# ConvFFN norm's row from two rounded diagonals, inside the second third of the first value unit

## The chip, the cores and the metric

The kernel runs on one core of a Trainium2 chip, in one launch. The metric is the device time in microseconds (us), taken as the median of a few executions. The core's engines are TensorE (PE in the profile, its weight loads PEld), VectorE (DVE), ScalarE (ACT), GpSimd (POOL) and SyncE (SP, which issues most DMAs). Each engine works through its own instructions in order and waits on semaphores for the others.

## The reference

One step of a streaming encoder layer for 1024 prompt rows and 64 sample rows of width 1024. What matters here is the second half, the ConvFFN:

```python
h = rms_norm(x, norm2_g)            # x * rsqrt(mean(x*x, -1) + 1e-6) * g
f_gate, f_val = jnp.split(h @ w_up, 2, axis=-1)      # 2 x 2816 columns
f_gate, new_f = causal_dwconv(f_gate, st_f, dw_f)    # 3 taps, per channel
x = x + (jax.nn.silu(f_gate) * f_val) @ w_down
```

Everything is fp32. Before it come a norm, an input projection, two mixers (one with a layer norm) and their merge through w_o; after it a final norm.

## The kernel before

Activations lie with channels on the partitions and the 1092 = 4 + 1024 + 64 time columns (W) along the free axis, in three thirds of 364. A product of full precision is made of three rounded (fp32r) ones: each operand is split into a high part, rounded by ScalarE, and a low part, the rest, which VectorE subtracts. `products` (L462 on) issues high x high, high x low and low x high, one matmul each. A **unit** is one block of 128 output channels: for each third, 8 tiles of 128 input channels, 3 matmuls each, so 24 matmuls a third and 72 a unit. Units of even number write PSUM banks X, odd ones banks Y; a third pair of banks, S, serves for small things. Per unit, SyncE loads the weights, ScalarE rounds them (`split_hi`), VectorE subtracts (`split_lo`, then semaphore wlo_done), and TensorE waits for wlo_done and for its banks to be emptied (x_out, y_out).

The ConvFFN's units are numbered from N_F, four to a group: N_F gate channels, N_F+1 value channels, N_F+2 and N_F+3 the same for the next 128 channels. N_F+4 is the first unit of the next group. The ConvFFN's norm isn't applied to its input: h_hi and h_lo hold x times the gain, and the factor of each time column, rsqrt of its mean square, is multiplied in behind the units, from a row rb2 that is the same on all partitions. The row is made while the first units run:

- `rms_columns`, behind unit N_F: nine fp32 matmuls with one column of ones sum the squares (L597), one column of factors per 128 time columns.
- `moments` (VectorE, L1259), then GpSimd's power -0.5 into r9 (L447), 128x9.
- `diagonals` (VectorE, L1263): the identity times r9, nine diagonal blocks side by side, 128x1152, fp32, in diag (part of xr).
- `rms_row(0)`, behind the first third of N_F+1: two fp32 matmuls of 512 columns, stationary operand a 128x128 tile of ones (L579), which put column sums, the row, on every partition. `rms_row(1)` is the last 128 columns (L581), in the second third of N_F+1 in front of its tile k = 3; it writes a bank that the first copy has to have left.
- `copy_row` (ScalarE, L885), twice: S to rb2, 1024 and 68 columns.
- Then VectorE starts group 0 (`ffn_group`): gate (L1356, times rb2), the split of N_F+2, state, taps, silu on ScalarE (L987), the factor again (L1390), value (L1395), sums and splits for the down product (L1414 to L1419, L1074), the gate, taps and split of the next channels, and with it the low weights of N_F+4. VectorE's order is that of the code.

The first ones come from a GpSimd memset (L420) at the start, next to ScalarE's warming activation (L783). The layer norm in the middle makes two rows by the same `row_of`, which stay as they are.

Of the kernel before, what the change touches and what calls it, by code (L numbers as in the profile page):

```python
# [5 lines left out]
F32 = mybir.dt.float32  # L6
# [4 lines left out]
P = 128  # L11
# [3 lines left out]
def streaming_encoder(nc: bass.Bass, ins, outs):  # L15
# [103 lines left out]
    def place(name, shape, dtype, offset=None):  # L119
        size = 4  # L120
        for s in shape[1:]:
            size *= s
        if offset is None:
            offset = at[0]
            at[0] += -(-size // 64) * 64
            assert at[0] <= nc.sbuf_usable_end
        return nc.alloc_sbuf_tensor_at(name, shape, dtype, offset=offset), offset
# [4 lines left out]

    cols, _ = place("cols", [P, NC], F32)
    ident, _ = place("ident", [P, P], F32)
    ones, _ = place("ones", [P, P], F32)
    state, _ = place("state", [P, 2 * H * (KB + KF) + 2 * HA * KA], F32)
    state_rows, _ = place("state_rows", [P, 4, P], F32)
    stats, _ = place("stats", [P, 64], F32)
# [7 lines left out]
    w_lo, w_lo_at = place("w_lo", [P, 2, KD * P], F32R)  # L146
    t0, _ = place("t0", [P, W], F32)
    t1, _ = place("t1", [P, W], F32)
    xr, _ = place("xr", [P, 3 * D], F32)

    U_AT = KD * W - KA * UW
    u_in = mid[:, U_AT:].rearrange("p (c n) -> p c n", c=KA)
# [64 lines left out]
    ss, ms, rs = stats[:, 0:NT], stats[:, NT:2 * NT], stats[:, 2 * NT:3 * NT]  # L217
    m9, r9 = stats[:, 3 * NT:4 * NT], stats[:, 4 * NT:5 * NT]
    half = stats[:, 5 * NT:6 * NT]
    ST_B = 2 * HA * KA  # L220
    ST_F = ST_B + 2 * H * KB

# [8 lines left out]
    with ExitStack() as ctx:  # L231
# [4 lines left out]
        def sem(name):  # L236
            return ctx.enter_context(nc.semaphore(name))
# [17 lines left out]
        hhi_done, hlo_done = sem("hhi_done"), sem("hlo_done")  # L255
        qhi_done, qlo_done = sem("qhi_done"), sem("qlo_done")

        const_done, mean_done, rs_done, pads_done = sem("const_done"), sem("mean_done"), sem("rs_done"), sem("pads_done")

        warm = sem("warm")  # L260
        ss_done, sq_done, silu_done, state_done = sem("ss_done"), sem("sq_done"), sem("silu_done"), sem("state_done")

        xhat_done, hist_done, u_part, tap_done = sem("xhat_done"), sem("hist_done"), sem("u_part"), sem("tap_done")
        b_step, ln_step, prod_done, stat_step = sem("b_step"), sem("ln_step"), sem("prod_done"), sem("stat_step")
        f_step, y_done = sem("f_step"), sem("y_done")


        wo_part, added_part = sem("wo_part"), sem("added_part")
# [144 lines left out]
        @block.gpsimd  # L413
        def _(pool):
            pool.memset(ident[:, :], 0.0).then_inc(const_done, 1)
            pool.wait_ge(const_done, 1)
            pool.affine_select(out=ident[:, :], in_=ident[:, :], compare_op=ALU.not_equal, fill=1.0, base=0,
                               pattern=[[-1, P]], channel_multiplier=1).then_inc(const_done, 1)
            pool.memset(half, -0.5).then_inc(const_done, 1)
            pool.memset(ones[:, :], 1.0).then_inc(const_done, 1)  # L420
            for part in (h_hi, h_lo):
                pool.memset(part[:, :, 0:P0].bitcast(F32), 0.0).then_inc(const_done, 1)
            for part in (q_hi, q_lo):
                pool.memset(part[:, :, 0:P0].bitcast(F32), 0.0).then_inc(const_done, 1)
            pool.memset(u_in[:, :, 0:HA - P0], 0.0).then_inc(const_done, 1)

            def rms_of_rows(t, rows, base):
                pool.wait_ge(ss_done, base + t + 1)
                pool.tensor_scalar(ms[0:rows, t:t + 1], ss[0:rows, t:t + 1], 1.0 / D, RMS_EPS,
                                   ALU.mult, ALU.add).then_inc(mean_done, 1)  # L430
                pool.wait_ge(mean_done, base + t + 1)
                pool.tensor_tensor(rs[0:rows, t:t + 1], ms[0:rows, t:t + 1], half[0:rows, 0:1],
                                   ALU.pow).then_inc(rs_done, 1)

            for t, (_, _, rows, _) in enumerate(TILES):
                rms_of_rows(t, rows, 0)

            pool.wait_ge(b_step, B_STEPS * KB)
            pool.memset(e_b[:, CVW:SW], 0.0).then_inc(pads_done, 1)
            pool.wait_ge(s_out, S_VAR + 1)  # L440
            pool.tensor_tensor(r9, m9, half, ALU.pow).then_inc(rs_done, 1)
            pool.wait_ge(qlo_done, KB + 2 * KA)
            pool.memset(stream[:, :, 0:P0], 0.0).then_inc(pads_done, 1)
            pool.wait_ge(s_full, S_XT + NT - SKIP)
            pool.memset(sq2, 0.0).then_inc(stat_step, 1)
            pool.wait_ge(s_out, S_MS + 1)
            pool.tensor_tensor(r9, m9, half, ALU.pow).then_inc(rs_done, 1)  # L447
            pool.wait_ge(hlo_done, KD)
            pool.memset(sum7[:, :, :], 0.0).then_inc(sums_zero, 1)
            pool.wait_ge(silu_done, KA + 2)  # L450
            for total in (sum1, sum6):
                pool.memset(total[:, :, :], 0.0).then_inc(sums_zero, 1)
            for t, (_, _, rows, _) in enumerate(TILES):
                pool.wait_ge(ss_done, NT + t + 1)
                pool.tensor_scalar(ms[0:rows, t:t + 1], ss[0:rows, t:t + 1], 1.0 / D, RMS_EPS,
                                   ALU.mult, ALU.add).then_inc(mean_done, 1)
                pool.wait_ge(mean_done, NT + t + 1)
                pool.tensor_tensor(rs[0:rows, t:t + 1], ms[0:rows, t:t + 1], half[0:rows, 0:1],
                                   ALU.pow).then_inc(rs_done, 1)
# [3 lines left out]
        def _(pe):  # L463
# [110 lines left out]
            def row_of(src, part):  # L574
# [7 lines left out]
                    last.then_inc(s_full, 1)  # L582
                return run

            def mean_row(part):
                def run():
                    if part == 0:
                        pe.wait_ge(ln_step, 3)
                        pe.wait_ge(pads_done, 1)
                    pe.wait_ge(s_out, S_MEAN + part)  # L590
                    row_of(e_b, part)()
                return run
# [82 lines left out]
            def rms_row(part):  # L675
                def run():
                    if part == 0:
                        pe.wait_ge(stat_step, KD + 2)
                    pe.wait_ge(s_out, S_R2 + part)
                    row_of(diag, part)()  # L680
                return run

            unit(N_F, 0, 0, x_out, X_F0, KD, h_hi, h_lo, (None, None, rms_columns), before=ffn_in, w_low=wf_lo)
            unit(N_F + 1, 0, 0, y_out, Y_F0, KD, h_hi, h_lo, (rms_row(0),), w_low=wf_lo,
                 before=lambda c: (lambda k: rms_row(1)() if k == 3 else None) if c == 1 else None)
            unit(N_F + 2, 0, 0, x_out, X_F0 + 1, KD, h_hi, h_lo, w_low=wf_lo)
            unit(N_F + 3, 0, 0, y_out, Y_F0 + 1, KD, h_hi, h_lo, w_low=wf_lo)

# [91 lines left out]
        def _(act):  # L780
# [22 lines left out]
                act.activation(h_hi[:, :, c0:c0 + rows], input_banks(t, rows), ACT.Copy).then_inc(hhi_done, 1)  # L803


            square_rows(0)
            square_rows(1)
            input_hi(0)
# [263 lines left out]
        def _(dve):  # L1072
# [184 lines left out]
            def moments(use, n, eps):  # L1257
                dve.wait_ge(s_full, use + 1 - SKIP)
                dve.tensor_scalar(m9, S[:, 0, 0:NT], 1.0 / n, eps, ALU.mult, ALU.add).then_inc(s_out, 1)  # L1259

            def diagonals(done, count):
                dve.wait_ge(rs_done, count)
                dve.tensor_tensor(diag.rearrange("p (t n) -> p t n", t=NT),  # L1263
                                  ident[:, :].rearrange("p (a n) -> p a n", a=1).to_broadcast([P, NT, P]),
                                  r9.rearrange("p (t a) -> p t a", a=1).to_broadcast([P, NT, P]),
                                  ALU.mult).then_inc(done, 1)

            moments(S_VAR, DA, LN_EPS)
            split_lo(N_P1 + 4, 4, i)
# [78 lines left out]
            split_lo(N_WO + 3, 2, i, lo=wf_lo)  # L1348
            add_squares(i, 1)
            moments(S_MS, D, RMS_EPS)  # L1350
            diagonals(stat_step, NT + 2)


            def gate(f, n):
# [232 lines left out]
```

## Time and profile before

| | us |
|---|---|
| median of 3 runs | 1446.57 |
| lowest and highest | 1446.32, 1447.23 |
| the profiled execution, its time | 1446.53 |
| its span | 1444.4 |
| TensorE matmuls busy | 1422.8 |
| TensorE weight loads busy | 1409.0 |
| VectorE busy | 1004.2 |
| ScalarE busy | 348.8 |

The span runs from the first to the last instruction of the profiled execution; the time holds 2.1 us around it. Matmul records overlap their neighbours, so what one costs is read from the distance between starts, not from its duration. Times in the rows count from the start of the span.

### The profile page before, as it was taken

What the parts mean: (1) busy time and instruction counts of PE and PEld (TensorE: products, weight loads), DVE (VectorE), ACT (ScalarE), POOL (GpSimd) and SP (SyncE); (2) the same over time, 40 slices, a digit from 0 to 9 for tenths busy, and PEclk for the clock granted to TensorE, in tenths of its full rate; (3) what the DMA queues carried; (4) which work ended last, traced back from release to release, by engine and by line L of the source; (5) the groups of instructions that cost most, each with busy time, mean ns of one, the idle gap of its engine ahead of it and who ended that gap; (6) DMA issues with size and microseconds to landing.
All of it is one profiled execution on the core that took longest, in us unless ns stands there. A gap on an engine that the chain in (4) does not pass through costs nothing.

```text
span 1444.4 us, 22332 instructions
## 1 busy us (share of the span) xinstructions
PE 1422.8 (99%) x8978; PEld 1409.0 (98%) x8978; DVE 1004.2 (70%) x1135; ACT 348.8 (24%) x378; POOL 34.7 (2%) x57
## 2 busy tenths in 40 slices
PE   6999999999999999999999999999999999999997
PEld 5999999999999999999999999999999999999996
DVE  6575889855652225336887878787878788787887
ACT  5321111111253224115303031211111121212124
POOL 3000000000000000001100000000000000000002
PEclk9999999999999999999999999999999999999999
DMA  5111111011112122111111111111111111111113
GB/s 194 53 44 44 44 44 44 29 44 44 44 59 83 63 72 66 44 44 44 44 45 44 47 45 53 44 44 44 44 44 57 30 58 29 58 29 59 57 36 125
DMA packets 107899, 77.19 MB, mean 53 GB/s; under 512 B 2469, under 2 KB 101527, under 8 KB 107863
## 3 DMA queue, kind: packets, MB, share of 16 engines
q1 hardware_dynamic: 106631, 72.22, 16.2%
q10 hardware_dynamic: 1232, 4.46, 0.9%
q8 instruction: 26, 0.43, 0.1%
q14 instruction: 10, 0.08, 0.0%
HBM read 72.04 MB, written 4.63 MB: 53 GB/s over the span
## 4 chain that ended last, share of the span: by engine, by line
PE 95%; DVE 2%; issue 1%; ACT 1%; DMA 0%; POOL 0%; SPq 0%; POOLq 0%; ACTq 0%
PE XYS L468 77%; PE XYS L705 5%; PE XYS L706 5%; PE XYS L707 5%; PE XYS L773 1%; PE XYS L774 1%; PE XYS L775 1%; PE XYS L754 1%; PE XYS L631 1%; PE XYS L524 0%; DVE tf L1370 0%; DMA xr<-in_x_prompt 0%; PE XYS L597 0%; PE XYS L579 0%; DVE wf_lo L1074 0%
## 5 line engine op out<-in xcount | busy, mean ns | idle before, releaser
L468 PE MATMUL XYS<-h_hi,w_hi 128*128 128x364 f32 (+2 forms) x2112 | 694.3, 329 | 2.8 <-issue 2.4
L468 PE MATMUL XYS<-h_lo,w_hi 128*128 128x364 f32 (+2 forms) x2112 | 693.3, 328 | 0.0
L468 PEld LDWEIGHTS XYS<-h_hi,w_hi 128*128 128x128 f32 x2112 | 397.7, 188 | 4.4 <-issue 3.7
L468 PEld LDWEIGHTS XYS<-h_lo,w_hi 128*128 128x128 f32 x2112 | 397.4, 188 | 0.5 <-issue 0.5
L468 PE MATMUL XYS<-h_hi,w_lo 128*128 128x364 f32 (+1 forms) x1056 | 346.9, 329 | 0.0
L468 PE MATMUL XYS<-h_hi,wf_lo 128*128 128x364 f32 (+3 forms) x1056 | 346.4, 328 | 0.0
L790 ACT ACTIVATE w_hi<-w_raw 128x1024 fp32r<-128x1024 f32 (+1 forms) x104 | 103.2, 992 | 584.0 <-PE XYS L468 392.2
L1074 DVE TENSOR_TENSOR w_lo<-w_raw,w_hi 128x1024 fp32r<-128x1024 f32 (+1 forms) x60 | 64.8, 1080 | 193.6 <-ACT w_hi L790 193.6
L468 PEld LDWEIGHTS XYS<-h_hi,w_lo 128*128 128x128 f32 x1056 | 198.7, 188 | 0.0
L468 PEld LDWEIGHTS XYS<-h_hi,wf_lo 128*128 128x128 f32 x1056 | 198.3, 188 | 0.0
L1127 DVE SCALAR_TENSOR_TENSOR res<-mid,cols,res 128x1118 f32<-128x1118 f32 (+1 forms) x120 | 165.8, 1382 | 18.1 <-DVE res L1127 17.8
L705 PE MATMUL XYS<-qb_hi,wb_hi 128*128 128x272 f32 x560 | 162.1, 290 | 0.0
L1461 DVE TENSOR_TENSOR res<-XYS,res 128x544 f32<-128x544 f32 x160 | 115.9, 724 | 3.6
L705 PEld LDWEIGHTS XYS<-qb_hi,wb_hi 128*128 128x128 f32 x560 | 105.2, 188 | 1.2 <-DVE tf L1356 0.2
L706 PE MATMUL XYS<-qk_lo,wb_hi 128*128 128x272 f32 x320 | 92.1, 288 | 0.0
L707 PE MATMUL XYS<-qb_hi,wk_lo 128*128 128x272 f32 x320 | 92.0, 288 | 0.0
L987 ACT ACTIVATE tf<-tf 128x1092 f32<-128x1092 f32 x22 | 24.6, 1119 | 270.1 <-DVE tf L1370 270.1
L1461 DVE TENSOR_TENSOR sum<-XYS,sum 128x544 f32<-128x544 f32 x120 | 85.9, 723 | 2.7
L1370 DVE SCALAR_TENSOR_TENSOR tf<-tf,cols,tf 128x1088 f32<-128x1088 f32 (+1 forms) x88 | 69.2, 787 | 6.7 <-DVE tf L1368 0.2
L706 PE MATMUL XYS<-qt_lo,wb_hi 128*128 128x272 f32 x240 | 69.0, 288 | 0.0
L707 PE MATMUL XYS<-qb_hi,ws_lo 128*128 128x272 f32 x240 | 68.8, 287 | 0.0
L468 PE MATMUL XYS<-q_hi,w_hi 128*128 128x364 f32 (+1 forms) x192 | 63.8, 332 | 0.0
(167 smaller groups left out, 1380.0 us busy)
## 6 DMA issues: line engine op xcount, KB each, us to landing
w_raw<-in_w_up SPq DMA_DIRECT2D x44, 512.0 KB, 3.7
w_raw<-in_w_in SPq DMA_DIRECT2D x36, 512.0 KB, 3.6
wk<-in_w_down SPq DMA_DIRECT2D x11, 1024.0 KB, 4.9
xr<-in_x_prompt SPq DMA_DIRECT2D x8, 512.0 KB, 4.2
xr<-in_x_prompt ACTq DMA_DIRECT2D x8, 512.0 KB, 3.8
w_raw<-in_w_o SPq DMA_DIRECT2D x8, 512.0 KB, 3.4
out_y_prompt<-out_rows SPq DMA_DIRECT2D x8, 512.0 KB
w_raw<-in_w_b_out SPq DMA_DIRECT2D x8, 256.0 KB, 2.6
```

What stands on the lines that cost most here:

```text
L468: done = pe.matmul(dst, w, act[:, k, cols[0]:cols[1]], start=(first and p == 0), stop=(last and p == 2))
L631: last = pe.transpose(S[:, k // 4, (k % 4) * P:(k % 4) * P + rows], xr[0:rows, s * D + k * P:s * D + (k + 1) * P], ident[0:rows, 0:rows])
L705: pe.matmul(dst, wb_hi[:, w_h, rows], qb_hi[:, q_h, a:b], start=True, stop=False)
L706: pe.matmul(dst, wb_hi[:, w_h, rows], q_low[:, q_k, q_0 + a:q_0 + b], start=False, stop=False)
L707: last = pe.matmul(dst, w_low[:, w_k, rows], qb_hi[:, q_h, a:b], start=False, stop=True)
L754: last = pe.transpose(XYS[0:rows, TURN_AT[t % 2] + k // 4, (k % 4) * P:(k % 4 + 1) * P], stream[:, k, c0:c0 + rows], ident[:, :])
L790: act.activation(w_hi[:, s, 0:k_tiles * P], w_raw[:, s, 0:k_tiles * P], ACT.Copy).then_inc(whi_done, 1)
L987: act.activation(sl, tf1[:, :], ACT.Silu).then_inc(silu_done, 1)
L1074: dve.tensor_tensor(out, full, hi.bitcast(F32), ALU.subtract).then_inc(done, 1)
L1127: dve.scalar_tensor_tensor(dst, mid[:, bass.ds(U_AT + c * UW + k, CVW)], col("dw_a", k * KA + c), dst, ALU.mult, ALU.add).then_inc(tap_don ...
L1370: dve.scalar_tensor_tensor(out, src, col("dw_f", k * KF + f), out, ALU.mult, ALU.add).then_inc(f_step, 1)
L1461: dve.tensor_tensor(x, XYS[:, b:b + 2, R0:512], x, ALU.add).then_inc(down_added, 1)
```

## The change

The factors r9 are rounded to fp32r (r9_hi), the rest goes to m9, and VectorE spreads each over a diagonal of its own: diag_hi, where diag lay, and diag_lo, over the squares' sum, which has been read by then. The ones tile becomes fp32r, filled by ScalarE from a row of state_rows that GpSimd sets to one; where the layer norm uses it, the same bytes are read as fp32. TensorE then makes each stretch of the row from two fp32r matmuls, ones x diag_hi and ones x diag_lo, summed in PSUM. The first part moves from behind the first third of N_F+1 to tile k = 3 of its second third, the second part from k = 3 to k = 6. Ahead of its first part TensorE waits for a new semaphore, diag_step, as well.

```diff
-    ones, _ = place("ones", [P, P], F32)
+    ones_r, _ = place("ones", [P, P], F32R)
+    ones = ones_r[:, :].bitcast(F32)
...
-    xr, _ = place("xr", [P, 3 * D], F32)
+    xr, xr_at = place("xr", [P, 3 * D], F32)
+    diag_hi, _ = place("diag_hi", [P, SW], F32R, xr_at + 4 * SW)
+    diag_lo, _ = place("diag_lo", [P, SW], F32R, xr_at)
...
+    r9_hi = stats[:, 6 * NT:7 * NT].bitcast(F32R)
...
-            pool.memset(ones[:, :], 1.0).then_inc(const_done, 1)
+            pool.memset(state_rows[:, 1, :], 1.0).then_inc(const_done, 1)
...
+            def row_of_diagonals(part):
+                for c in range(2) if part == 0 else (2,):
+                    n = min(512, SW - c * 512)
+                    pe.matmul(S[:, c % 2, 0:n], ones_r[:, :], diag_hi[:, c * 512:c * 512 + n], start=True, stop=False)
+                    last = pe.matmul(S[:, c % 2, 0:n], ones_r[:, :], diag_lo[:, c * 512:c * 512 + n], start=False, stop=True)
+                last.then_inc(s_full, 1)
+
             def mean_row(part):
                 def run():
                     if part == 0:
+                        pe.wait_ge(ones_done, 1)
...
             def rms_row(part):
                 def run():
                     if part == 0:
+                        pe.wait_ge(diag_step, 3)
                         pe.wait_ge(stat_step, KD + 2)
                     pe.wait_ge(s_out, S_R2 + part)
-                    row_of(diag, part)()
+                    row_of_diagonals(part)
                 return run
...
-            unit(N_F + 1, 0, 0, y_out, Y_F0, KD, h_hi, h_lo, (rms_row(0),), w_low=wf_lo,
-                 before=lambda c: (lambda k: rms_row(1)() if k == 3 else None) if c == 1 else None)
+            unit(N_F + 1, 0, 0, y_out, Y_F0, KD, h_hi, h_lo, w_low=wf_lo,
+                 before=lambda c: (lambda k: rms_row(0)() if k == 3 else rms_row(1)() if k == 6 else None) if c == 1 else None)
...
+            act.wait_ge(const_done, 4)
+            act.activation(ones_r[:, :], state_rows[:, 1, :], ACT.Copy).then_inc(ones_done, 1)
             square_rows(0)
...
+            def spread(out, column, signal):
+                dve.tensor_tensor(out.rearrange("p (t n) -> p t n", t=NT),
+                                  ident[:, :].rearrange("p (a n) -> p a n", a=1).to_broadcast([P, NT, P]),
+                                  column.rearrange("p (t a) -> p t a", a=1).to_broadcast([P, NT, P]),
+                                  ALU.mult).then_inc(signal, 1)
...
-            diagonals(stat_step, NT + 2)
+            dve.wait_ge(rs_done, NT + 2)
+            dve.tensor_copy(r9_hi, r9).then_inc(diag_step, 1)
+            dve.wait_ge(diag_step, 1)
+            sub(m9, r9, r9_hi, diag_step)
+            spread(diag_hi[:, :], r9_hi.bitcast(F32), diag_step)
+            dve.wait_ge(diag_step, 2)
+            spread(diag_lo[:, :], m9, stat_step)
```

TensorE, from the end of the first third of unit N_F+1 on, before. The 360-column rows are its last two matmuls, the 364-column ones the second third's.

```order
1969 L468 MATMUL XYS<-h_lo,w_hi 128x360
1970 L468 MATMUL XYS<-h_hi,wf_lo 128x360
1971 L579 MATMUL XYS<-xr,ones 128x512 x2
1972 L468 MATMUL XYS<-h_hi,w_hi 128x364
1973 L468 MATMUL XYS<-h_lo,w_hi 128x364
1974 L468 MATMUL XYS<-h_hi,wf_lo 128x364
```

The same engine in the changed kernel, from tile k = 2 of the second third on.

```order
1977 L472 MATMUL XYS<-h_hi,w_hi 128x364
1978 L472 MATMUL XYS<-h_lo,w_hi 128x364
1979 L472 MATMUL XYS<-h_hi,wf_lo 128x364
1980 L592 MATMUL XYS<-diag_hi,ones 128x512
1981 L593 MATMUL XYS<-diag_lo,ones 128x512
1982 L592 MATMUL XYS<-diag_hi,ones 128x512
1983 L593 MATMUL XYS<-diag_lo,ones 128x512
1984 L472 MATMUL XYS<-h_hi,w_hi 128x364
```

The row's first part now stands nine matmuls later (1971 was the first place behind the third, and 1980 is the tenth), with four passes for two fp32 products; nine matmuls further on follow two passes of 128 columns.

VectorE, from the mean squares (stats<-XYS) to the first work of group 0, before; tf<-XYS,rb is the gate.

```order
371 L1259 TENSOR_SCALAR stats<-XYS 128x9
372 L1263 TENSOR_TENSOR xr<-ident,stats 128x1152
373 L1515 MEMSET tf_81 128x4
374 L1356 TENSOR_TENSOR tf_80<-XYS,rb_82 128x1092
375 L1074 TENSOR_TENSOR wf_lo<-w_raw,w_hi 128x1024
```

The same stretch in the changed kernel.

```order
369 L1274 TENSOR_SCALAR stats<-XYS 128x9
370 L1370 CAST stats<-stats 128x9
371 L1089 TENSOR_TENSOR stats<-stats 128x9
372 L1277 TENSOR_TENSOR diag_hi<-ident,stats 128x1152
373 L1277 TENSOR_TENSOR diag_lo<-ident,stats 128x1152
374 L1539 MEMSET tf_83 128x4
375 L1380 TENSOR_TENSOR tf_82<-XYS,rb_84 128x1092
```

One diagonal has become a rounding, a subtraction and two diagonals; the gate still follows behind the wait for both copies.

## Rows read from the trace of the kernel before

**Rows 1.** The page, first part and the clock's line: busy time, share, instructions.

```profile
PE 1422.8 (99%) x8978; PEld 1409.0 (98%) x8978; DVE 1004.2 (70%) x1135; ACT 348.8 (24%) x378; POOL 34.7 (2%) x57
...
PEclk9999999999999999999999999999999999999999
```

**Rows 2.** Chain of waits, 674 to 750 us: start, length, what.

```profile
676.42 0.18 DVE stats L1259
...
679.86 4.31 issue
...
714.21 0.13 issue
```

**Rows 3.** VectorE's timeline, 678 to 727 us: start, length, instruction, idle before.

```profile
678.50 1.36 DVE L1263 TENSOR_TENSOR xr<-ident,stats 128x1152 f32<-128x1152 f32 x1 [1.92 <-POOL stats L447]
684.17 1.29 DVE L1356 TENSOR_TENSOR tf<-XYS,rb 128x1092 f32<-128x1092 f32 x1 [4.31 <-issue]
...
690.24 0.17 DVE L1382 COPY tf<-cols 128x2 f32<-128x2 f32 x1
690.45 0.23 DVE L1368 TENSOR_SCALAR tf<-tf,cols 128x2 f32<-128x2 f32 x1
...
726.71 1.29 DVE L1356 TENSOR_TENSOR tf<-XYS,rb 128x1092 f32<-128x1092 f32 x1 [0.29 <-PE XYS L468]
```

**Rows 4.** ScalarE's timeline, the two copies of the row.

```profile
682.18 1.03 ACT L885 ACTIVATE rb<-XYS 128x1024 f32<-128x1024 f32 x1 [2.58 <-PE XYS L579]
683.90 0.23 ACT L885 ACTIVATE rb<-XYS 128x68 f32<-128x68 f32 x1 [0.69 <-PE XYS L581]
```

**Rows 5.** Who waited for whom, 676 to 716 us: total us, times, longest.

```profile
ACT tf L987 <- DVE tf L1370: 11.6, 2, 5.8
ACT w_hi L790 <- DMA w_raw<-in_w_up: 11.1, 2, 9.3
...
ACT wb_hi L1001 <- DVE ws L1419: 3.8, 1, 3.8
...
DVE wf_lo L1074 <- ACT w_hi L790: 1.7, 1, 1.7
DVE wk_lo L1074 <- ACT wb_hi L1001: 1.3, 1, 1.3
```

**Rows 6.** TensorE's timeline, end of unit N_F+3 and start of N_F+4.

```profile
713.70 0.33 PE L468 MATMUL XYS<-h_lo,w_hi 128*128 128x364 f32 x1
713.87 0.33 PE L468 MATMUL XYS<-h_hi,wf_lo 128*128 128x364 f32 x1
714.33 0.43 PE L468 MATMUL XYS<-h_hi,w_hi 128*128 128x360 f32 x1
714.60 0.33 PE L468 MATMUL XYS<-h_lo,w_hi 128*128 128x360 f32 x1
```

**Rows 7.** ScalarE's timeline at the start: its first work on x.

```profile
3.99 1.06 ACT L797 ACTIVATE t<-xr 128x1024 f32<-128x1024 f32 x1 [1.75 <-DMA xr<-in_x_prompt]
```

**Rows 8.** TensorE's timeline, second third of N_F+1 with both parts of the row.

```profile
680.27 1.88 PE L579 MATMUL XYS<-xr,ones 128*128 128x512 f32 x4
...
682.15 0.32 PE L468 MATMUL XYS<-h_lo,w_hi 128*128 128x364 f32 x1
...
683.48 0.38 PE L581 MATMUL XYS<-xr,ones 128*128 128x128 f32 x2
```

**Rows 9.** TensorE's timeline in the last stage: fp32r matmuls of 512 columns.

```profile
1405.08 0.40 PE L775 MATMUL XYS<-wk_lo,qf_hi 128*128 128x512 f32 x1
1405.32 0.40 PE L773 MATMUL XYS<-wd_hi,qf_hi 128*128 128x512 f32 x1
```

**Rows 10.** TensorE's timeline, eight transposes of 128 columns and the matmul behind.

```profile
445.50 1.03 PE L631 MATMUL XYS<-ident,xr 128*128 128x128 f32 x8
446.30 0.41 PE L468 MATMUL XYS<-q_hi,w_hi 128*128 128x360 f32 x1
```

**Rows 11.** Line L1263: duration ns min/median/max, first and last start us.

```profile
L1263 DVE TENSOR_TENSOR xr<-ident,stats x2: 1357/1358/1359, 410.2 to 678.5; 128x1152 f32<-128x1152 f32 x2
```

**Rows 12.** TensorE's timeline in its first unit.

```profile
20.73 0.51 PE L468 MATMUL XYS<-h_hi,w_hi 128*128 128x364 f32 x1
21.04 0.50 PE L468 MATMUL XYS<-h_lo,w_hi 128*128 128x364 f32 x1
```

More of the change, by code:

```diff
@@ L256, in streaming_encoder @@
         qhi_done, qlo_done = sem("qhi_done"), sem("qlo_done")
-        const_done, mean_done, rs_done, pads_done = sem("const_done"), sem("mean_done"), sem("rs_done"), sem("pads_done")
+        const_done, mean_done, rs_done, pads_done, ones_done = sem("const_done"), sem("mean_done"), sem("rs_done"), sem("pads_done"), sem("ones_done")
         warm = sem("warm")
@@ L264, in streaming_encoder @@
         b_step, ln_step, prod_done, stat_step = sem("b_step"), sem("ln_step"), sem("prod_done"), sem("stat_step")
-        f_step, y_done = sem("f_step"), sem("y_done")
+        f_step, y_done, diag_step = sem("f_step"), sem("y_done"), sem("diag_step")
         wo_part, added_part = sem("wo_part"), sem("added_part")
@@ L1259, in moments @@
                 dve.tensor_scalar(m9, S[:, 0, 0:NT], 1.0 / n, eps, ALU.mult, ALU.add).then_inc(s_out, 1)
+            def spread(out, column, signal):
[3 more added lines that the diff above has]
+                                  ALU.mult).then_inc(signal, 1)
             def diagonals(done, count):
                 dve.wait_ge(rs_done, count)
[L1263 to L1266, printed above, removed]
+                spread(diag, r9, done)
             moments(S_VAR, DA, LN_EPS)
```

## Prediction

> **What bounds the kernel now.** I read the page first. TensorE's matmuls and its weight loads are busy for 99% and 98% of the span [rows 1], so a microsecond taken from it looks like a microsecond of time. A share over the whole span doesn't say who is late where the edit lies, so the chain of waits around it came next [rows 2]. It leaves TensorE at 676.42 us, when the nine sums of squares are done, and comes back only at 714.33. Between lie GpSimd's power, VectorE's diagonal, a piece called issue, and then 30 us in which VectorE works through the first feed-forward group, handing over to ScalarE and back.
>
> The timelines tell why. VectorE sits still for 4.31 us before it starts the gate of group 0 at 684.17 [rows 3]. What it waits for is the two copies of the norm's row; the second runs from 683.90 for 0.23 us [rows 4]. Between the gate and the split of unit N_F+4's weights, VectorE's waits are for ScalarE (1.7 us for w_hi, 1.3 for wb_hi and others of that kind), and ScalarE's are for VectorE (twice 5.8 us, 3.8 us); its one wait for a DMA besides, for the weights of N_F+4, is behind it by 706.25, well before VectorE comes to that split [rows 5]. Such a stretch moves as one piece with the gate. TensorE sees its end: the chain has the split end at 714.21 [rows 2], and TensorE, which issued its last matmul at 713.87 and could have issued the next 0.17 us later, at 714.04, starts the unit at 714.33, with the next start 0.27 us behind that instead of 0.17 [rows 6]. It is about 0.4 us late there, so the VectorE chain has no slack. Until 714.33 the bound is the time at which the norm's row has been copied; TensorE's own work since 680 is hidden behind it.
>
> **Start of the kernel.** The ones are now written by GpSimd into a row of state_rows (a memset of the same size in the same place of its queue) and copied by ScalarE to an fp32r tile. ScalarE gets one more 128x128 activation behind its warming one; a copy of 128x68 took 0.23 us and one of 128x1024 1.03 us [rows 4], so this takes 0.23 to 0.4 us. ScalarE's next work waits 1.75 us for the first rows of x, up to 3.99 [rows 7]. Cost: nothing. Without that wait it would be its 0.3 us. TensorE's wait for the ones sits in front of a row near 385 us, long after.
>
> **VectorE, added.** Instead of one diagonal (1.36 us from 678.50) there are a rounding of nine columns, a subtraction of nine columns and two diagonals. Small dependent operations follow each other at 0.21 us (690.24, 690.45), and the longer of this size last 0.23 [rows 3]. At most that is 678.50 + 2 x 0.24 + 2 x 1.36 = 681.70; independent neighbours overlap a little, so it may be 681.4. They are not on the path as long as TensorE asks later than this.
>
> **TensorE, moved and made cheaper.** Before, the first part of the row stands right behind the first third of unit N_F+1. It starts at 680.27, and the first matmul that is back in step with the stream starts at 682.15, one step of 0.17 us behind the row's end: 682.15 - 0.17 = 681.98, thus 1.71 us [rows 8]. Now nine matmuls of the second third go first. Nine took 681.98 to 683.48, 1.50 us [rows 8], so the row starts at 680.27 + 1.50 = 681.77. That is 0.07 to 0.35 us after VectorE is done: no wait, though just. Its four passes have 512 columns of fp32r operands. The last stage has the same shape and type, and starts them 0.24 us apart (0.23 between some), each lasting 0.40 [rows 9]; four at 0.235 are 0.94 us, to 682.71, with the last result at 682.47 + 0.40 = 682.87. ScalarE's first copy (1.03 us [rows 4]) is done by 683.93. Nine more matmuls later, at 682.71 + 1.50 = 684.21, comes the second part, two passes of 128 columns. Its bank was freed 0.28 us earlier, so no wait. For the pair from start to end I have the 0.38 us of the fp32 pair before as the upper bound [rows 8]; 128-column transposes start 0.10 us apart [rows 10], and the last of two lasts as long as any short pass, 0.22 (0.40 less 384 columns at the 0.17 us of 364): 0.32. It ends at 684.54 against 683.48 + 0.38 = 683.86.
>
> **The sum.** The second part ends 0.68 us later. The copy behind it and the gate have the same lengths as before, so the gate starts at 684.17 + 0.68 = 684.85, and the split for N_F+4, TensorE's start there and all behind it move by 0.68. In short: +1.50 (nine matmuls first) - 0.77 (four passes, 0.94 for 1.71) - 0.05 (the pair). TensorE's own saving of 0.77 us brings it to that unit at 713.27, where it waits until 715.01: what it saves is waited away, 1.74 us instead of 0.3. After that nothing absorbs the delay: VectorE's gate at 726.71 waits 0.29 us for the unit that TensorE has just finished [rows 3], so both move together. The profiled run took 1446.53 us with a span of 1444.4; plus 0.68 it is 1447.21, and the median of the three runs (1446.57) plus 0.68 is 1447.25. I forecast 1447.2. The ends of this case: +0.58 if the short pair and the 512-column passes (0.23) are at their quickest, +0.95 if VectorE's diagonals end 0.27 us past TensorE's request; with the runs' own spread (1446.32 to 1447.23) that is 1446.8 to 1448.1.
>
> **A rule on the spacing.** The trace has fp32r matmuls of 512 columns, each with its own weight load, 0.24 us apart [rows 9]. The Trainium skill (TensorE: Matmul & The Clock Gate, Back-to-back issue gap) gives 131 ns for such a stream in a real kernel. By that figure the four passes would be an estimated 0.52 us and the sum +0.26; the trace doesn't agree, and its rows are used.
>
> **Rivals.**
> A, TensorE is the bound after all: the 0.4 us in front of N_F+4 are a handover's latency or missing records, and the saving of 0.77 us shows. Time 1446.57 - 0.77 = 1445.8. For it stands the 99% [rows 1]; against it the chain, whose links from 684.17 on are VectorE's and ScalarE's, and the wider spacing behind 714.33 [rows 2, 6]. The Trainium skill (Perfetto Trace Analysis, Identifying the Most-Contended Engine) takes the busy share of weight loads as the measure for TensorE; at 98% that would speak for this rival. Chance 9%.
> B, VectorE late: the rounding into fp32r, the two small operations, or writes beside GpSimd's memset of sum7 make the diagonals end after 681.77. Each 0.1 us beyond goes through one for one. At +0.5 us: 1447.7. Against it, the diagonal beside that memset at 678.5 took 1.36 us, as the one at 410.2 did without [rows 11]. Chance 10%.
> C, clock: TensorE stands still for 1.7 us in front of N_F+4, longer than anywhere since its first units. If its clock fell to 1.2 GHz, the unit would run as the first matmuls did, 0.31 us apart instead of 0.17 for about ten of them [rows 12], 1.4 us on top of 0.68: 1448.6. Against it, the clock's row reads full in every slice [rows 1]; but it does so over the slow matmuls at the start too, so the spacing has to be read and not that row. Chance 3%.
> D, slower beyond doubt, in that the change doesn't do what it says: the passes over high and low diagonals run no faster than fp32's. Place: the two parts of the row. Price: each 512-column pass then costs what one fp32 product of that width did, 1.71 / 2 = 0.86 us, so the four are 3.4 us instead of 0.94 and the pair 0.2 us longer; the gate is 0.68 + 2.5 + 0.2 = 3.4 us later, 1449.9. It passes 2.9 us from 0.79 us per pass on. Against it stand rows of the same operand types at 0.24 [rows 9]. Chance 2%.
>
> **How the numbers follow.** Forecast 74%, A 9%, B 10%, C 3%, D 2%, something not seen 2%. A measurement of this kernel can tell about 0.2%, 2.9 us, from no change (1443.7 to 1449.5). All cases but D, half of the unseen and a little of C lie inside. Faster 1%, same 96%, slower 3%. The range takes in the forecast's own ends, A, B and C: 1445.7 to 1448.7.
>
> **What would show it.** In the changed profile: passes of the row at 681.8 and 684.2, the first four 0.235 us apart; both diagonals ended before 681.77; the last copy ending near 684.8; the gate starting near 684.85; a pause of TensorE of about 1.7 us before N_F+4, which starts near 715.0; the chain of waits passing through the same VectorE operations; and later stages as long as before, all shifted by 0.7. It is wrong if TensorE is seen to wait in front of the row, if N_F+4 starts before 714.33, or if the stretch from the gate to 714 us changes its length.

## Result and profile after

| | before | changed |
|---|---|---|
| median of 13 runs each | 1446.63 us | 1449.87 us |
| lowest, highest | 1446.25, 1447.52 | 1448.39, 1450.88 |
| ratio changed / before, 95% interval | | 1.0019 [1.0012, 1.0027] |
| span of the profiled execution | 1444.4 | 1447.9 |

The changed kernel is slower, by 3.2 us in the medians and by 1.7 to 3.9 us by the interval. The forecast was 1447.2, its range ended at 1448.7.

VectorE's timeline of the changed kernel, from the mean squares to the gate of group 0 (start, length, instruction, idle before and who ended it), answers [rows 3]:

```profile
677.27 0.17 DVE L1274 TENSOR_SCALAR stats<-XYS 128x9 f32<-128x9 f32 x1 [4.14 <-PE XYS L609]
679.35 1.85 DVE L1370 CAST stats<-stats 128x9 fp32r<-128x9 f32 x1 [1.92 <-POOL stats L451]
681.24 0.17 DVE L1089 TENSOR_TENSOR stats<-stats 128x9 f32<-128x9 f32 x1
681.33 1.35 DVE L1277 TENSOR_TENSOR diag_hi<-ident,stats 128x1152 fp32r<-128x1152 f32 x1
682.60 1.35 DVE L1277 TENSOR_TENSOR diag_lo<-ident,stats 128x1152 fp32r<-128x1152 f32 x1
687.20 1.28 DVE L1380 TENSOR_TENSOR tf<-XYS,rb 128x1092 f32<-128x1092 f32 x1 [3.25 <-issue]
```

The one line that I had not expected is the second: the rounding of nine columns lasts 1.85 us. All other lines have the length that the prediction gave them. GpSimd's timeline at that moment shows what ends together with it:

```profile
677.52 1.80 POOL L451 TENSOR_TENSOR stats<-stats 128x9 f32<-128x9 f32 x1 [97.01 <-DVE stats L1274]
679.27 1.92 POOL L453 MEMSET sum<- 128x2176 f32 x1
```

The memset of sum7 runs from 679.27 to 681.19, the rounding from 679.35 to 681.20. The low diagonal thus ends at 683.95 (682.60 + 1.35). TensorE's timeline (answers [rows 8]) has the row start 0.10 us behind that, with 1.29 us idle in front of it, which the profile puts down to issue:

```profile
682.44 0.32 PE L472 MATMUL XYS<-h_hi,wf_lo 128*128 128x364 f32 x1
684.05 0.47 PE L592 MATMUL XYS<-diag_hi,ones 128*128 128x512 f32 x1 [1.29 <-issue]
684.36 0.39 PE L593 MATMUL XYS<-diag_lo,ones 128*128 128x512 f32 x1
684.59 0.39 PE L592 MATMUL XYS<-diag_hi,ones 128*128 128x512 f32 x1
684.82 0.40 PE L593 MATMUL XYS<-diag_lo,ones 128*128 128x512 f32 x1
685.05 0.33 PE L472 MATMUL XYS<-h_hi,w_hi 128*128 128x364 f32 x1
...
686.56 0.22 PE L592 MATMUL XYS<-diag_hi,ones 128*128 128x128 f32 x1
686.62 0.28 PE L593 MATMUL XYS<-diag_lo,ones 128*128 128x128 f32 x1
```

Without the wait the row would have started one step behind 682.44, at 682.61; it starts 1.44 us later. The passes are 0.23 us apart behind the first. At the end of the stretch TensorE waits again, now in front of unit N_F+4 (answers [rows 6]), and the profile names VectorE's split as what ended it:

```profile
715.45 0.33 PE L472 MATMUL XYS<-h_hi,wf_lo 128*128 128x364 f32 x1
717.34 0.43 PE L472 MATMUL XYS<-h_hi,w_hi 128*128 128x360 f32 x1 [1.56 <-DVE wf_lo L1089]
717.61 0.33 PE L472 MATMUL XYS<-h_lo,w_hi 128*128 128x360 f32 x1
717.78 0.32 PE L472 MATMUL XYS<-h_hi,wf_lo 128*128 128x360 f32 x1
```

All times of the changed execution hold a shift from the kernel's start, so I compare distances. Three marks cut an execution in three: the start of the nine sums (18 passes), the start of N_F+4, the end of the span. TensorE's timeline at the sums, before and changed:

```profile
674.32 2.06 PE L597 MATMUL XYS<-ones,xr 128*128 128x1 f32 x18
```

```profile
675.17 2.06 PE L609 MATMUL XYS<-ones,xr 128*128 128x1 f32 x18
```

| us | before | changed | difference |
|---|---|---|---|
| start to the sums | 674.32 | 675.17 | +0.85 |
| sums to N_F+4 | 40.01 | 42.17 | +2.16 |
| N_F+4 to the end | 730.07 | 730.56 | +0.49 |
| span | 1444.4 | 1447.9 | +3.50 |

So there are three pieces, and the prediction had only a part of the middle one.

### The profile page after: what moved, and what is told of

Its sections match the earlier page's. It is cut to its first block, busy times and chain, and to the rows that moved or that the text cites. A ratio compares the mean times of both kernels' runs of the same rounds, so it can differ in the third digit from the quotient of the medians.

```text
span 1447.9 us, 22337 instructions
## 1 busy us (share of the span) xinstructions
PE 1423.5 (98%) x8978; PEld 1410.0 (97%) x8978; DVE 1007.4 (70%) x1138; ACT 349.0 (24%) x379; POOL 34.4 (2%) x57
## 4 chain that ended last, share of the span: by engine, by line
PE 93%; DVE 4%; DMA 1%; ACT 1%; issue 1%; POOL 0%; SPq 0%; POOLq 0%; ACTq 0%
PE XYS L472 75%; PE XYS L718 5%; PE XYS L719 5%; PE XYS L720 5%; DVE tf L1394 1%; PE XYS L786 1%; PE XYS L787 1%; PE XYS L788 1%; PE XYS L528 1%; PE XYS L643 1%; PE XYS L767 0%; DMA xr<-in_x_prompt 0%; DMA w_raw<-in_w_up 0%; DVE wf_lo L1089 0%; DVE res L1490 0%
```

## Experiments

Each was run ten times, and the kernel before 19 to 31 times beside it on the same chip; every profile is of one execution. H is the theory that the rounding had to wait for GpSimd's memset, F its rival that rounding so few columns is slow by itself.

**The memset held back** (changed kernel):

```diff
             pool.wait_ge(hlo_done, KD)
+            pool.wait_ge(stat_step, KD + 2)
             pool.memset(sum7[:, :, :], 0.0).then_inc(sums_zero, 1)
```

> The changed kernel, with GpSimd's memset of sum7 held back until the low diagonal is written. Theory H (held): VectorE's rounding of nine columns lasted 1.85 us because it had to wait for that memset (679.27 + 1.92 = 681.19; the rounding ended at 681.20). Then it lasts about 0.2 us here, the low diagonal ends about 1.6 us earlier against the sums, TensorE does not wait in front of the row, and unit N_F+4 starts 0.7 us later against the kernel before, not 2.1: time about 1447.3. Theory F (form): a copy into fp32r of so few columns costs 1.85 us by itself; then the rounding is as long as before, and the time stays at about 1449 or above.

Measured: 1448.40 us against 1446.81, ratio 1.0010 [1.0001, 1.0020]. VectorE's timeline:

```profile
678.53 0.17 DVE L1371 CAST stats<-stats 128x9 fp32r<-128x9 f32 x1 [1.92 <-POOL stats L451]
678.74 0.17 DVE L1090 TENSOR_TENSOR stats<-stats 128x9 f32<-128x9 f32 x1
678.83 1.35 DVE L1278 TENSOR_TENSOR diag_hi<-ident,stats 128x1152 fp32r<-128x1152 f32 x1
680.10 1.35 DVE L1278 TENSOR_TENSOR diag_lo<-ident,stats 128x1152 fp32r<-128x1152 f32 x1
```

TensorE's, at the row and at N_F+4:

```profile
681.78 0.39 PE L593 MATMUL XYS<-diag_hi,ones 128*128 128x512 f32 x1
...
715.00 0.43 PE L473 MATMUL XYS<-h_hi,w_hi 128*128 128x360 f32 x1 [1.56 <-DVE wf_lo L1090]
```

The same instruction takes 0.17 us: F falls. TensorE starts the row at 681.78 without a wait, and from the sums (674.35) to N_F+4 (715.00) it is 40.65 us, +0.64 against before; the prediction's sum was +0.68. The time, however, is 1.1 us over what H expected, and in the trace the stretch behind N_F+4 is 0.8 us longer (730.9).

**Rounding by a product** (changed kernel, memset in its place):

```diff
-            dve.tensor_copy(r9_hi, r9).then_inc(diag_step, 1)
+            dve.tensor_tensor(r9_hi, r9, ones[:, 0:NT], ALU.mult).then_inc(diag_step, 1)
```

> The changed kernel, with the rounding written as a product with ones (two operands) instead of a copy; the memset stays where it is. Theory H, in the shape that only the one-operand copy has to wait for the memset: 0.17 us for the rounding, as the two-operand subtraction behind it, and the same time as with the memset held back, about 1447.3. Theory H in the shape that any small operation waits: 1.85 us again, about 1449. Theory F, that rounding nine columns into fp32r is slow whatever the instruction: 1.85 us as well.

Measured: 1448.35 us, ratio 1.0009 [1.0000, 1.0019]; sums to N_F+4 40.66 us, the rest 730.8, as in the first experiment (730.9). VectorE's and GpSimd's timelines, the latter's memset in the second fence:

```profile
678.82 0.17 DVE L1370 TENSOR_TENSOR stats<-stats,ones 128x9 fp32r<-128x9 f32 x1 [1.92 <-POOL stats L451]
```

```profile
678.73 1.92 POOL L453 MEMSET sum<- 128x2176 f32 x1
```

A rounding with two operands, in the middle of the memset, takes 0.17 us. What waits is the one-operand copy, not small operations in general and not rounding. The Trainium skill (SBUF — State Buffer, Who interferes with whom) has just that: VectorE's copy and cast can take a port pair that GpSimd shares, and whoever comes second is blocked for the other's whole instruction, while a VectorE instruction with two operands is only in the way of a GpSimd instruction that reads. These traces agree, as far as they go: the cast lasted 1.85 us and the product 0.17 beside a memset, which only writes. A GpSimd instruction that reads was not tried here.

**A copy in the kernel before**, nine fp32 columns, its result unused:

```diff
+            dve.wait_ge(rs_done, NT + 2)
+            dve.tensor_copy(stats[:, 6 * NT:7 * NT], r9).then_inc(pads_done, 1)
             diagonals(stat_step, NT + 2)
```

> The kernel before, with nothing but a copy of nine fp32 columns to fp32, unused, in front of its diagonal. Theory H: the copy lasts about 1.85 us beside the memset; the diagonal then ends at 678.50 + 1.87 + 1.36 = 681.73 instead of 679.86, TensorE waits 1.4 us in front of the row, and all moves by 1.4 to 1.5 us: 1448.1. Theory F (rounding is what is slow): the copy lasts 0.2 us, the diagonal still ends before TensorE's 680.27, and the time is that of the kernel before, 1446.6.

Measured: 1447.50 us, ratio 1.0003 [0.9993, 1.0013]; sums to N_F+4 40.29 us, +0.28. VectorE's timeline:

```profile
679.42 1.86 DVE L1352 COPY stats<-stats 128x9 f32<-128x9 f32 x1 [1.92 <-POOL stats L447]
679.51 1.78 DVE L1263 TENSOR_TENSOR xr<-ident,stats 128x1152 f32<-128x1152 f32 x1
```

The copy waits as in the changed kernel, with no rounding in it. My price for it was wrong: the diagonal needs nothing from the copy, starts 0.09 us behind it and ends with it, 1.78 us for 1.36. It ends 6.05 us behind the start of the sums (5.54 before), and TensorE had 0.41 us to spare (679.86 to 680.27), so of 1.7 us lost on the copy only 0.28 reach N_F+4. In the changed kernel the subtraction reads what the rounding writes, and 2.16 - 0.64 = 1.5 us arrive.

**A quarter of the memset in its place** (changed kernel; the other three quarters behind the low diagonal):

```diff
-            pool.memset(sum7[:, :, :], 0.0).then_inc(sums_zero, 1)
+            pool.memset(sum7[:, 0:1, :], 0.0)
+            pool.wait_ge(stat_step, KD + 2)
+            pool.memset(sum7[:, 1:MH, :], 0.0).then_inc(sums_zero, 1)
```

> The changed kernel, with only a quarter of the memset of sum7 in its place and the rest held back until the low diagonal is written. If the rounding waits until the GpSimd instruction that runs has ended, it lasts about a quarter of the memset's 1.92 us, near 0.5, and the time lies near that with the memset held back (diagonals end 0.3 us later, within TensorE's margin or 0.3 beyond): 1447.4 to 1447.7. If a memset of any length costs the rounding the same, 1.85 us stay and the time is about 1449.5.

Measured: 1448.53 us, ratio 1.0010 [1.0000, 1.0020]; sums to N_F+4 40.80 us. VectorE's rounding and GpSimd's quarter:

```profile
679.55 0.49 DVE L1372 CAST stats<-stats 128x9 fp32r<-128x9 f32 x1 [1.92 <-POOL stats L451]
```

```profile
679.46 0.55 POOL L453 MEMSET sum<- 128x544 f32 x1
```

The rounding lasts as long as the memset does, 0.49 for 0.55, 1.85 for 1.92: it waits for the end of the instruction that runs. The stretch is as H gives it. The time is 0.8 us past the range that was expected, and this trace doesn't put that down to the last stage: N_F+4 to the end is 730.1 us, as before. What is late in it is the start, with the sums at 675.37.

**The row only moved** (kernel before, fp32 row at k = 3 and k = 6):

```diff
-            unit(N_F + 1, 0, 0, y_out, Y_F0, KD, h_hi, h_lo, (rms_row(0),), w_low=wf_lo,
-                 before=lambda c: (lambda k: rms_row(1)() if k == 3 else None) if c == 1 else None)
+            unit(N_F + 1, 0, 0, y_out, Y_F0, KD, h_hi, h_lo, w_low=wf_lo,
+                 before=lambda c: (lambda k: rms_row(0)() if k == 3 else rms_row(1)() if k == 6 else None) if c == 1 else None)
```

> The kernel before, with only the two parts of the fp32 row moved to tiles k = 3 and k = 6 of the second third. If the norm's row sets the time through VectorE's first group, as the prediction had it, unit N_F+4 starts 1.5 us later (nine matmuls), and the time is 1448.1. If TensorE is the bound (rival A), nothing changes, since TensorE does the same work: 1446.6.

Measured: 1448.17 us against 1446.82, ratio 1.0009 [0.9999, 1.0019]. From the sums (674.37) to N_F+4 it is 41.50 us, +1.49, and the rest is 730.0 as before. TensorE's timeline:

```profile
713.93 0.33 PE L468 MATMUL XYS<-h_hi,wf_lo 128*128 128x364 f32 x1
715.87 0.43 PE L468 MATMUL XYS<-h_hi,w_hi 128*128 128x360 f32 x1 [1.61 <-DVE wf_lo L1074]
```

TensorE does the same work in the same time up to 713.93 and then waits for VectorE. The norm's row sets the time of this stretch; rival A falls.

**Slack made in front of N_F+4.** Two pieces of VectorE's work are taken out of the stretch behind the gate: a subtraction of 2.42 us goes to where VectorE stood still for 4.1 us, and the split for N_F+4 goes ahead of the last long tap. Once on the kernel before, once on the changed kernel with the memset held back.

```diff
             add_squares(i, 1)
+            dve.wait_ge(hlo_done, 4 * KD)
+            c12, c22 = stream[:, 0:MH, P0 + HN:W], stream[:, MH:KD, P0 + HN:W]
+            dve.tensor_tensor(c12, c12, c22, ALU.subtract).then_inc(block_done, 1)
...
                 for k in range(TAPS_F):
+                    if first and k == 2:
+                        split_lo(N_F + 4, 4, i, lo=wf_lo)
                     conv(2 * i + 1, k)
-                if not last:
+                if not first and not last:
                     split_lo(N_F + 4, 4, i, lo=wf_lo)
...
-                    if first:
-                        dve.tensor_tensor(C12, C12, C22, ALU.subtract).then_inc(block_done, 1)
```

> The kernel before, with two pieces of VectorE's work taken out of the stretch behind the gate: the subtraction of two quarters of the stream goes in front of the moments, where VectorE stood still 4.1 us, and the split for N_F+4 goes in front of the last long tap. TensorE should then no longer wait at N_F+4: 0.4 us faster than the kernel before, 1446.2. If that pause was a handover's latency and no wait, there is no gain.

> The changed kernel with the memset held back and the same two pieces of VectorE's work moved. If what TensorE saves in the row (0.77 us) was waited away in front of N_F+4 and is only hidden, it shows now, besides the 0.4 us of that pause: 1.2 us faster than the kernel before, 1445.4, and 0.8 faster than the kernel before with those two moves. If the saving is not there, both give the same.

Measured: 1446.83 us on the kernel before, ratio 0.9998 [0.9989, 1.0008], and 1446.38 us on the changed one, ratio 0.9998 [0.9988, 1.0007], both against 1446.82: no difference that the times can tell. The traces can. In both, TensorE goes into N_F+4 without a pause. On the kernel before, the first 360-column matmul there is at 714.95 with the sums at 675.24, thus 39.71 us; on the changed one at 713.18 with 674.25, 38.93 us:

```profile
714.95 0.33 PE L468 MATMUL XYS<-h_hi,w_hi 128*128 128x360 f32 x1
```

```profile
713.01 0.33 PE L473 MATMUL XYS<-h_hi,wf_lo 128*128 128x364 f32 x1
713.18 0.33 PE L473 MATMUL XYS<-h_hi,w_hi 128*128 128x360 f32 x1
```

The pause was a wait, and the row in rounded passes does save TensorE 39.71 - 38.93 = 0.78 us. The prediction had 0.77, hidden. It is hidden in the changed kernel because what the row releases is VectorE's work, and that had no slack.

**The ones by ScalarE** (kernel before with only this part of the change) asks about the first piece, +0.85 us up to the sums:

```diff
...
-            pool.memset(ones[:, :], 1.0).then_inc(const_done, 1)
+            pool.memset(state_rows[:, 1, :], 1.0).then_inc(const_done, 1)
...
+            act.wait_ge(const_done, 4)
+            act.activation(ones_r[:, :], state_rows[:, 1, :], ACT.Copy).then_inc(ones_done, 1)
             square_rows(0)
```

> The kernel before, with only the ones tile made by ScalarE from GpSimd's row. In the changed profile the whole kernel ran 0.85 us later already at the ninth-columns sums (675.33 against 674.48), from the start on. Theory N (no part of the change): the clock rose later in that one execution, and this kernel takes the time of before, 1446.6 within 0.3. Theory S (start): the extra activation or its semaphore holds the start back, and 0.8 us show here: 1447.4.

Measured: 1446.88 us, ratio 0.9998 [0.9988, 1.0008]: this part costs nothing that the times can tell. Its sums started at 675.36. Over all sixteen profiled executions the sums start between 674.1 and 675.4, early and late with either row. What differs is seen at 22 us, before and changed:

```profile
22.30 1.04 PE L524 MATMUL XYS<-ident,mid 128*128 128x128 f32 x8
```

```profile
22.31 1.91 PE L528 MATMUL XYS<-ident,mid 128*128 128x128 f32 x8
```

Eight transposes at the same moment take almost twice as long in the second. There TensorE starts its 364-column matmuls 0.30 us apart up to about 24 us and 0.17 us apart behind that; in the first, that step comes at about 22 us. That is the ratio of its two clock levels, 1.2 and 2.4 GHz, but the granted clock reads 1.00 from 20 to 30 us in both, so the level is inferred from the pace. Either kernel has starts of both kinds (the changed one with the memset held back at 674.35, the kernel before with the ones by ScalarE at 675.36), so the 0.85 us belong to the execution and not to the change.

**The changed kernel again:**

> The changed kernel once more, for a second trace of it. The stretch from the nine sums to TensorE's start of unit N_F+4 should be 2.1 to 2.2 us longer than before again (42.2 against 40.0 us); the start of the kernel up to the sums may lie anywhere between the 674.3 and 675.4 us that the nine kernels so far showed. If the last load of w_up is again seen to land 5.5 us or more after its issue (4.8 before), the last stage is 0.5 to 0.8 us longer as well; if it lands after 4.8, that part was chance.

Measured: 1449.31 us against 1446.92, ratio 1.0016 [1.0006, 1.0026]; sums to N_F+4 42.18 us, rounding 1.86 us, last load of w_up landing after 5.0 us, rest 730.1. The middle piece stands; the last one is 0.04 us here and was 0.49 in the first trace.

**The last piece: a late load.** In the changed kernel and in both versions with the rounding freed, the last load of w_up (SyncE, 512 KB) lands later. DMA issues in that stretch of the kernel before, and of the version with the memset held back (us from issue to landing at the end):

```profile
w_raw<-in_w_up SPq DMA_DIRECT2D x1, 512.0 KB, 4.8
gf_row<-in_final_g SPq DMA_DIRECT2D x1, 512.0 KB, 6.2
```

```profile
w_raw<-in_w_up SPq DMA_DIRECT2D x1, 512.0 KB, 5.7
gf_row<-in_final_g SPq DMA_DIRECT2D x1, 512.0 KB, 6.4
```

VectorE's timeline of the latter has the split wait for it, and TensorE's, in the last stage, the consequence:

```profile
1387.58 1.23 DVE L1090 TENSOR_TENSOR wf_lo<-w_raw,w_hi 128x1024 fp32r<-128x1024 f32 x1 [0.71 <-ACT w_hi L804]
```

```profile
1406.02 0.51 PE L787 MATMUL XYS<-wd_hi,qf_hi 128*128 128x512 f32 x1 [0.66 <-DVE qf_lo L1090]
```

The load of the final gain is issued 0.6 us behind that of the weights. Theory T says that it shares the DMA engines with it. The test holds it back, and the four small stores behind it with it, once on the version with the memset held back, once on the kernel before, once on everything together:

```diff
+            sp.wait_ge(whi_done, N_F + 4 * G)
             sp.dma_start(gf_row, ins["final_g"].rearrange("(a d) -> a d", a=1).to_broadcast([P, D])).then_inc(gf_in, 16)
```

> The changed kernel with the memset held back, and with SyncE's load of the final gain (and the four stores behind it) held back until ScalarE has read the last weights of w_up. With the gain's load beside it, that last load landed after 5.7 us, and the stage behind unit N_F+4's start was 0.8 us longer than in the kernel before. Theory T (the two loads share the DMA engines and the weights come late): without that company it lands in under 4.8 us, and the time falls from 1448.4 to about 1447.5. Theory U (the late stage has another cause): 1448.4 stays.

> The kernel before with the same load held back. Its last load of w_up landed after 4.8 us, and nobody waited for it in the profile; Theory T then expects no change, 1446.8, or a few tenths less if some executions land late. Theory U: no change either. A gain of 0.8 us as large as in the changed kernel would say that the last stage had that wait before as well.

> All together: the changed kernel with the memset held back, two pieces of VectorE's work taken out of the stretch behind the gate, and the load of the final gain held back. The stretch from the sums to the end was 769.75 us with the late landing in it (0.7) against 770.08 before. Theory T: it becomes 769.1, and the time is 1.0 to 1.2 us under the kernel before, about 1445.7. Theory U: 1446.4 as without the last edit.

| | median us | before | ratio, 95% interval | landing | N_F+4 to the end |
|---|---|---|---|---|---|
| memset held back, without this | 1448.40 | 1446.81 | 1.0010 [1.0001, 1.0020] | 5.7 | 730.9 |
| with it | 1447.35 | 1446.92 | 1.0003 [0.9994, 1.0013] | 4.3 | 730.2 |
| kernel before, with it | 1446.98 | 1446.92 | 0.9999 [0.9990, 1.0009] | 3.6 | 730.1 |
| all together | 1446.15 | 1446.92 | 0.9995 [0.9986, 1.0005] | 4.2 | 730.1 |

Without that company the load lands 1.4 us earlier (5.7, 4.3) and the last stage is 0.7 us shorter, as theory T has it; the loads and the stores were not told apart. The changed kernel without both mishaps is 0.4 us over the kernel before by the medians, in an interval that holds 1, and 0.73 us (770.81 against 770.08) from the sums to the end in the traces, where the forecast had 0.68. But the company is not what tells the two kernels apart: the kernel before gains 1.2 us on that load as well (4.8, 3.6), and with the gain held back on both sides the changed kernel's still lands 0.6 to 0.7 us later (4.2 and 4.3 against 3.6). The last row is the shortest of all traces. From the sums to the end it is 769.07 us against 770.08, so 1.0 us shorter in the traces; its median is 0.8 us lower, but the interval holds 1, so a gain is not shown by the times.

Why the load lands later in these kernels than in the one before, was still open. Delay alone doesn't do it: the kernel with the row only moved is 1.5 us late and lands after 4.6. The last two kernels add nothing but three tiny, unused VectorE products to the kernel before (the second the ones by ScalarE as well):

```diff
             add_squares(i, 1)
+            for spare in range(3):
+                dve.tensor_tensor(stats[:, 54 + 3 * spare:57 + 3 * spare], half[:, 0:3], half[:, 3:6], ALU.mult).then_inc(pads_done, 1)
             moments(S_MS, D, RMS_EPS)
```

> The kernel before with three more tiny VectorE products (three columns each, unused) in front of the moments, where VectorE stands still for 4.1 us. Theory L (a longer VectorE program moves where its later instructions are loaded, and one of those loads meets the last load of w_up): that load lands 5.0 to 5.7 us after its issue, and the time rises by 0.5 to 0.9 us to about 1447.5. Otherwise: 4.6 to 4.8 us and the time of the kernel before, 1446.8.

> The same with the ones made by ScalarE besides, so that VectorE's program is three and ScalarE's one instruction longer, as in the changed kernel. Theory L for both programs together: landing after 5.0 to 5.7 us and about 1447.5. If the programs' length has no part in it: 4.6 to 4.8 us and 1446.8, and the cause of the late landing stays open.

Measured: 1447.44 and 1447.15 us against 1446.81, ratios 1.0006 [0.9996, 1.0015] and 1.0003 [0.9993, 1.0012]; sums to N_F+4 40.01 and 40.02 us, exactly as before; landings after 5.6 and 5.4 us, N_F+4 to the end 730.7 and 730.6. The first of them:

```profile
w_raw<-in_w_up SPq DMA_DIRECT2D x1, 512.0 KB, 5.6
```

So three more instructions in VectorE's program seem to be enough, though they run 700 us earlier and cost nothing there. By medians alone it would not be shown (0.3 to 0.6 us, both intervals hold 1); it is the landing that shows it: 5.0 to 5.7 us in the eight executions with a VectorE program three instructions longer and the gain beside it, 4.6 to 4.8 in the five in which it is at most one longer. Within the eight, the four whose sums start by 674.7 us land after 5.6 to 5.7 us and the four that start later after 5.0 to 5.5, so the execution has a part in it too.

Why the length matters stays open, and theory L's reason is not what the traces show. DMA queues in the six microseconds from the issue of that load, in the kernel before (landing after 4.8 us) and in the changed one (5.5):

```profile
DMA packets 1464, 1.18 MB, mean 197 GB/s; under 512 B 73, under 2 KB 1335, under 8 KB 1462
q14 instruction: 2, 0.02, 0.6%
```

```profile
DMA packets 1457, 1.18 MB, mean 197 GB/s; under 512 B 71, under 2 KB 1328, under 8 KB 1455
q14 instruction: 2, 0.02, 0.6%
```

Two small instruction loads run there in both, and no other one has moved in; with the three spare products (5.6) it is two as well.

## Why the prediction was wrong

Step by step, in its order:

- **The bound.** Right. The row's release of VectorE's first group sets the time up to N_F+4: moved alone it cost 1.49 us (said: 1.50), and TensorE's saving (0.78 us, said 0.77) shows only where slack is made behind the gate.
- **Start of the kernel, at nothing.** Right: 1446.88 against 1446.81.
- **VectorE, added.** This is the step that failed. "At most that is 678.50 + 2 x 0.24 + 2 x 1.36 = 681.70" gave the rounding 0.24 us, from a row of a small operation with nothing beside it [rows 3]. It took 1.85. The bound was none, since it left out which engine worked at that moment, though rival B named the memset. B then was argued away by a row of the wrong kind: the diagonal that took 1.36 us beside the memset [rows 11] has two operands, and the new instruction one. The right row for it did not exist in the trace (none of the VectorE instructions beside a busy GpSimd there has one operand); that should have widened the bound to the memset's whole 1.92 us. With it: 678.50 + 1.9 + 0.1 + 2.6 = 683.1, 1.3 us behind TensorE's 681.77, and +0.68 becomes +2.0. Measured: +2.16. Rival B at its true size was the outcome, and had 10% at +0.5 us; the price it gave, one for one, held.
- **TensorE, moved and made cheaper.** Right in place and size: passes 0.23 us apart, the row at 681.78 where nothing holds it (said 681.77), gate and N_F+4 +0.64 (said +0.68).
- **"Later stages as long as before, all shifted".** Wrong by 0.49 us in the first trace of the changed kernel, by 0.04 in the second, and by 0.7 to 0.8 with the rounding freed. The last load of w_up had little margin before: it landed after 4.8 us, at 5.0 it costs nothing and at 5.4 it costs 0.5 us. Three more VectorE instructions, with nothing else of the change, are seen with such a late landing; by what way is open. No term of the sum looked at that.
- **Rivals.** A fell with the row only moved. C did not come: behind the 1.56 us that TensorE sat idle in front of N_F+4 it starts 0.27 us apart once, as before, and then 0.17 (717.61, 717.78). D did not come: 0.23 us a pass.
- **The rule on the spacing.** The figure of the Trainium skill (TensorE: Matmul & The Clock Gate, Back-to-back issue gap), 131 ns, was rightly put aside: 0.23 us again.
- **A slip of 0.1 us in the range:** 1446.32 + 0.58 and 1447.23 + 0.95 are 1446.9 and 1448.2, not 1446.8 and 1448.1. It changes nothing.

The two traces of the changed kernel give 2.16 us for the stretch (0.7 by the forecast's mechanism and 1.5 by the memset) and 0.04 to 0.49 for the late load, 2.2 to 2.65 together. The medians differ by 3.2 us, and by 2.4 in the second series. The rest lies within the spread of single executions, to which the start alone contributes up to 1.3 us: in the pair of traces above it is 0.85 of 3.50.

## What to carry over

When a change puts a one-operand copy or cast on VectorE's path, look what GpSimd does at that moment. Beside a memset its price was the rest of that memset, and a two-operand form of the same job did not pay it. A row of the trace bounds a new instruction only if it is of the same kind in the same company. And a saving on the engine that was busy for 99% was worth nothing here while what it released had no slack; find that slack first.

## What was not expected of the hardware

- A cast of 128x9 took 0.17 us alone and 1.85 us beside a GpSimd memset of 1.92 us, 0.49 beside one of 0.55; a product of the same size 0.17 us beside the long one.
- An independent VectorE instruction behind the blocked copy started 0.09 us behind it and ended with it (1.78 us for a 1.36 us diagonal), so 0.28 us of the delay came through, against 1.5 where the next instruction reads the result.
- With three more instructions in VectorE's program, a 512 KB load 700 us later landed after 5.6 us instead of 4.8, with the same two instruction loads beside it.
- Rounded passes of 128 columns start 0.06 us apart (686.56, 686.62), not at the 0.10 of the transposes.
